# V matmuls in two pieces, V rows asked 14 tokens behind U rows, and front slabs of two tiles wider apart, in a hybrid decoder step

## The diff under test

`add_rows` is called twice per four tokens, once for each half of the 1,024 columns, each half after a different spread (every second one). LAG goes from 8 to 14; LEAD stays 12 and the rings stay eight slots. Tiles 2 and 3 begin 12 and 16 tokens earlier in the order, and their places from 34 on are stretched by 1.3, so that their slabs stand further apart; the choice for tile 3 has a pace of 0.94 for 0.87.

```diff
-BEGINS = (-128.0, 3.0, 118.0, 240.0)
-CHOOSE_PACE = (0.55, 0.58, 0.78, 0.87, 1.5)
+BEGINS = (-128.0, 3.0, 106.0, 224.0)
+STRETCH = (1.0, 1.0, 1.3, 1.3)
+CHOOSE_PACE = (0.55, 0.58, 0.78, 0.94, 1.5)
...
+def stretched(n, at):
+    return BEGINS[n] + min(at, 34.0) + max(at - 34.0, 0.0) * STRETCH[n]
+
 def slab_at(n, i, ct=0):
-    return begins(n) + _SLAB_AT[i] + CT * ct
+    return stretched(n, _SLAB_AT[i] + CT * ct)
 def front_at(n, name):
-    return begins(n) + _F_AT[name]
+    return stretched(n, _F_AT[name])
...
-LAG, LEAD = 8, 12
+LAG, LEAD = 14, 12
...
-    def add_rows(k):
+    def add_rows(k, h):
         n, s = where(k)
-        pe.wait_ge(sem("e_hz"), k // BATCH + 1)
-        pe.wait_ge(v_in[k % RV // BATCH], 16 * BATCH * (k // RV + 1))
-        if s == 0 and 0 < n < NT:
-            pe.wait_ge(sem("e_ff"), n)
+        if h == 0:
+            pe.wait_ge(sem("e_hz"), k // BATCH + 1)
+            pe.wait_ge(v_in[k % RV // BATCH], 16 * BATCH * (k // RV + 1))
+            if s == 0 and 0 < n < NT:
+                pe.wait_ge(sem("e_ff"), n)
         r, b = s // BATCH, acc(n)
-        for h in range(2):
-            for c in range(BATCH):
-                mm = pe.matmul(...)
-        mm.then_inc(sem("e_mm"), BATCH)
+        for c in range(BATCH):
+            mm = pe.matmul(...)
+        if h:
+            mm.then_inc(sem("e_mm"), BATCH)
...
         spread(k)
-        if k % BATCH == 0 and k >= LEAD:
-            add_rows(k - LEAD)
+        if k % 2 == 0 and k >= LEAD:
+            add_rows(k // BATCH * BATCH - LEAD, k % BATCH // 2)
     for k in range(T - LEAD, T, BATCH):
-        yield k + LEAD + 0.5
-        add_rows(k)
+        for h in range(2):
+            yield k + LEAD + 0.5 + 0.5 * h
+            add_rows(k, h)
```

More of the change, by code:

```diff
@@ L2294, in spread @@
         mm.then_inc(sem("e_xb"), 1)
-    def add_rows(k):
+    def add_rows(k, h):
         n, s = where(k)
-        pe.wait_ge(sem("e_hz"), k // BATCH + 1)
-        pe.wait_ge(v_in[k % RV // BATCH], 16 * BATCH * (k // RV + 1))
-        if s == 0 and 0 < n < NT:
-            pe.wait_ge(sem("e_ff"), n)
-        r, b = s // BATCH, acc(n)
-        for h in range(2):
-            for c in range(BATCH):
-                mm = pe.matmul(ps[32 * c:32 * c + 32, b + h, :], e["hz"][:, (k + c) % RH, ZW // 2 - r:ZW // 2 - r + 32],
-                               e["V"][:, (k + c) % RV, h * 512:(h + 1) * 512], start=(r == 0), stop=(r == count(n) // BATCH - 1))
-        mm.then_inc(sem("e_mm"), BATCH)
+        if h == 0:
[3 more added lines that the diff above has]
+                pe.wait_ge(sem("e_ff"), n)
+        r, b = s // BATCH, acc(n)
+        for c in range(BATCH):
+            mm = pe.matmul(ps[32 * c:32 * c + 32, b + h, :], e["hz"][:, (k + c) % RH, ZW // 2 - r:ZW // 2 - r + 32],
+                           e["V"][:, (k + c) % RV, h * 512:(h + 1) * 512], start=(r == 0), stop=(r == count(n) // BATCH - 1))
+        if h:
+            mm.then_inc(sem("e_mm"), BATCH)
     yield -1.0
```

## What the kernel has to compute

```python
def peer_ffn(x, wq, subkeys, u_tab, v_tab):
    ...
    expert = expert.reshape(T, PEER_HEADS * PEER_TOPK)      # 128 rows per token
    gate = gate.reshape(T, PEER_HEADS * PEER_TOPK).astype(x.dtype)
    ...
    def apply(blk):
        x_b, e_b, g_b = blk
        hpre = jnp.einsum('tkd,td->tk', u_tab[e_b], x_b)
        return jnp.einsum('tk,tkd->td', g_b * jax.nn.gelu(hpre, approximate=False), v_tab[e_b])
```

## The kernel as it stood

| | us |
|---|---|
| time, median of 3 runs | 2288.49 (2283.97 to 2292.6) |
| the profiled execution | 2286.35 |
| its span in the profile | 2284.6 |
| busy: TensorE (PE) | 1594.9 (70%) |
| busy: VectorE (DVE) | 1378.2 (60%) |
| busy: GpSimd (POOL) | 1009.6 (44%) |
| busy: ScalarE (ACT) | 370.4 (16%) |

### One profiled run, no edit

The page is one execution under the profiler, slowest core; times in us unless marked ns, Lnnn a source line. Parts: engine busy times, 40 slices in busy tenths (PEclk is TensorE's granted clock), DMA queues, the critical chain, the costliest instruction groups (busy, mean ns, idle before and its releaser), DMA issues. The chain is left out here.

```text
span 2284.6 us, 31986 instructions
## 1 busy us (share of the span) xinstructions
PE 1594.9 (70%) x12733; PEld 1018.0 (45%) x12757; DVE 1378.2 (60%) x2885; ACT 370.4 (16%) x681; POOL 1009.6 (44%) x1082
## 2 busy tenths in 40 slices
PE   7989877671588787469888745978785545555554
PEld 6878667671366555036655501656652001000000
DVE  0087943857555447876544678645457766676744
ACT  0033323111123112013311101223011001000000
POOL 0000002100465445556445555635555667677674
PEclk9999989896599989579998955979987567556556
DMA  5222085650799999989999999989999999999997
GB/s 148 74 56 65 19 227 152 204 185 24 293 381 398 398 401 400 389 313 389 400 398 400 400 384 345 360 310 390 398 389 390 373 358 403 404 385 398 389 393 274
DMA packets 269940, 711.54 MB, mean 311 GB/s; under 512 B 27011, under 2 KB 81758, under 8 KB 268762
## 3 DMA queue, kind: packets, MB, share of 16 engines
q0 software_dynamic: 151376, 553.01, 63.0%
q1 hardware_dynamic: 115768, 155.67, 20.0%
q10 hardware_dynamic: 2650, 0.85, 0.2%
HBM read 687.71 MB, written 21.82 MB: 311 GB/s over the span
## 5 line engine op out<-in xcount | busy, mean ns | idle before, releaser
L2240 DVE CUSTOM_DVE_ANT_0 arena<-arena,ps 128x1024 f32<-128x1024 f32 x520 | 634.5, 1220 | 531.9 <-PE ps L2293 290.0
L2178 POOL DMA_INDIRECT arena<-peer_v_dram,arena x520 | 493.6, 949 | 537.5 <-PE ps L2305 411.3
L2173 POOL DMA_INDIRECT arena<-peer_u_dram,arena x520 | 493.5, 949 | 287.0 <-issue 139.1
L2293 PE MATMUL ps<-arena 48*128 48x512 bf16 x1040 | 253.5, 481 | 443.1 <-DVE arena L2240 425.1
L1339 PE MATMUL ps<-arena 128*128 128x128 f32 (+1 forms) x3072 | 429.6, 298 | 96.8 <-DMA arena<-w_in_dram 29.4
L1339 PEld LDWEIGHTS ps<-arena 128*128 128x128 f32 x3072 | 394.0, 206 | 163.0 <-issue 117.0
L2305 PE MATMUL ps<-arena 128*32 128x512 f32 x2080 | 367.1, 841 | 6.6 <-DMA arena<-peer_v_dram,arena 6.6
L2293 PEld LDWEIGHTS ps<-arena 48*128 48x128 bf16 x1040 | 52.9, 96 | 665.5 <-DVE arena L2240 527.9
L392 PE MATMUL ps<-arena 128*128 128x260 f32 x960 | 212.8, 385 | 1.6 <-ACTq L476 1.6
L392 PEld LDWEIGHTS ps<-arena 128*128 128x128 f32 x960 | 183.3, 191 | 30.1 <-issue 1.7
L2274 ACT ACTIVATE arena<-arena 128x4 f32<-128x4 f32 x130 | 26.7, 205 | 931.1 <-DVE arena L2240 930.9
(11 more groups left out here) (337 smaller groups left out, 1757.2 us busy)
## 6 DMA issues: line engine op xcount, KB each, us to landing
arena<-w_in_dram SPq DMA_DIRECT2D x32, 1024.0 KB, 12.5
arena<-peer_wq_dram SPq DMA_DIRECT2D x32, 1024.0 KB, 14.9
arena<-w_out_dram SPq DMA_DIRECT2D x16, 1024.0 KB, 15.7
arena<-w_in_dram SPq DMA_DIRECT2D x30, 512.0 KB, 3.8
arena<-peer_u_dram,arena POOLq DMA_INDIRECT x520, 7.7
arena<-peer_v_dram,arena POOLq DMA_INDIRECT x520
arena<-w_branch_a_dram SPq DMA_DIRECT2D x8, 1024.0 KB, 17.3
arena<-w_branch_b_dram SPq DMA_DIRECT2D x8, 1024.0 KB, 16.1
```

Source lines behind the costliest of these rows:

```text
L2173: pool.indirect_dma_start(e["U"][:, k % RU, :], None, a["peer_u"][0], offsets(k)).then_inc(u_in[k % RU // UB], 16)
L2178: pool.indirect_dma_start(e["V"][:, j % RV, :], None, a["peer_v"][0], offsets(j)).then_inc(v_in[j % RV // BATCH], 16)
L2240: dve.tensor_tensor_reduce(u, u, ps[:, 0:2, :], 1.0, 0.0, ALU.mult, ALU.add, e["hp"][:, c:c + 1]).then_inc(sem("e_h"), 1)
L2293: mm = pe.matmul(ps[:, h, :], e["pick"][r, i, :], e["xp"][r, g % 2, :], start=True, stop=True)
```

## Expected

From the eleventh slice on, DMA engines limit most slices; only weak ones give time back. Of 38 to 60 us there, with 10 us charged for slabs, it took 35 us as gain: 2253 us, between 2212 and 2295.

## On the chip

Run time went up by 5.6%.

The change made the kernel slower: 2422.91 us (median of 10 runs, 2401.7 to 2434.89) against 2295.32 us for the kernel before (10 runs), a ratio of 1.0562, 95% interval 1.0521 to 1.0603. The forecast was 2253 us, within 2212 to 2295.

The account below looks back on a forecast made before the run.

Parts of the forecast that it names:

- the wait of POOL for V slots would nearly vanish, and U would run further ahead: Whole span: with V asked 14 behind, POOL's 411 us wait for V slots nearly vanishes and U requests run further ahead.
- the price of asking V late: TensorE, in order, waiting for V asked two or three tokens before use: nothing in the sum for 2253 us.
- the way to the slower end: TensorE waits for late V, holding spreads and front matmuls: 0.3 us on 130 batches, 2327 us; slower had chance 0.14.
- the weak slices: Slices from the twelfth to the thirty-ninth below 400 GB/s, lacking 67 us in sum; some 35 batches lie there.
- the gain of the halves: V block in halves of 1.82 us: 1.1 to 1.7 us a batch go away, 38 to 60 us in weak slices.
- The moved slabs: Same bytes, but their recurrences meet the choosing of the tile before on VectorE: charged 10 us.

## Looking back

### Why the prediction was wrong

**The main cause of the slower time: V is asked so late that it lands after TensorE is free for it.** With V asked 14 tokens behind U instead of 8, TensorE waits 275.4 us for V rows, against 6.6 us before. In its order the next spread (the matmuls that lay a token's x over 128 partitions for VectorE) stands behind that wait, and behind the spread the next product, the U slot that this product frees, and the next requests for U and V. Two runs show that the lag is the cause. With the changed kernel's lag set from 14 to 12 and nothing else, the time fell from 2422.91 to 2322.15 us, from 5.6% above the kernel before to 1.6%. The lag of 14 alone in the kernel before, with the V block whole, took 2483.4 us, 8.5% more.

The halves have a cost of their own that this lag hides. Their second half comes two spreads later than the whole block did, and only then are a batch's four V slots free. With the halves alone, V asked 8 tokens behind, the kernel went from 2289 to 2519 us: POOL's wait for V slots (the eight buffers of V rows) rose from 411 to 620 us, and since the next U request stands behind the V request in POOL's order, VectorE's wait for U rose from 231 to 614 us. A lag of 14 takes that block away (POOL's wait for V slots is 14.3 us in the changed kernel). So the change lengthened the life of a V slot at its freeing end and cut it too short at its asking end.

So the parts don't add up. With a lag of 8 the halves cost 10%; with 14 the changed kernel, with halves and slabs, is faster than the whole block at 14 (1.0562 against 1.0854), and in the timelines a half of 1.93 us stands between V's landing and the next spread and not a block of 3.64 us. That this is the reason was not tested by itself, as the slabs differ too.

**Right: the wait of POOL for V slots would nearly vanish, and U would run further ahead.** The first went from 411.3 to 14.3 us; for the second, VectorE's wait for U went from 230.8 us to none in the trace after. Wrong was what that is worth: VectorE's wait for spreads rose from 290.0 to 569.1 us, and POOL waited 581.0 us for VectorE to free U slots. A wait taken from an engine that is not the limit came back as another wait of the same engine.

**The step that failed: the price of asking V late.** The prediction saw the way to the slower end, V asked two or three tokens before use with TensorE waiting in order, but put it at nothing in the sum for 2253 us and, as a rival, at 0.3 us on each of 130 batches, 39 us. The trace after has 275.4 us in 101 waits, 2.1 us for each of the 130 batches, seven times that. Not all of it is lost time, since TensorE's wait for products before its spreads fell from 425.1 to 244.1 us; the loss of 128 us in the measured times is 1.0 us a batch. That V would be late could be estimated ahead: counted from the end of the product that frees the U slot, a V gather is asked 1.24 us after its U gather (0.94 us of issue and 0.30 us behind it) and U gathers took a median of 7.7 us from issue to landing on the page before, while the three spreads that TensorE then has left before it needs that V take about 2 us each when they aren't held up (1.94 us from one to the next at 2167.92 and at 2172.06 in the trace before). Nine microseconds do not fit behind six. In the turn read from the trace after, V landed 5.6 us after POOL began to ask, 1.95 us too late.

The Trainium skill, "DMA: Bandwidth & Descriptors", section "Anatomy of one DMA — SWDGE (gpsimd) path", gives a fit for one DMA issued by GpSimd, 2.0 us plus its bytes over 436 GB/s; by that the 512 KB gather would take an estimated 3.2 us, and in that turn V would have been in time by half a microsecond. The trace has 5.6 us, with other gathers in flight, and decides.

**Not foreseen: that the halves move the release of the slots.** The prediction counted the halves as a gain of 38 to 60 us in the weak slices (those in which the DMA rate falls short of 400 GB/s), by the time that the next spread no longer waits. It did not ask what the end of the block signals. With the whole, unhalved block put two spreads later the kernel took 2650.18 us; with halves whose second one ends where the whole block had stood, 2304.8 us. So it is the place of the release that costs, and the halving itself at most 0.7% (ratio 1.0072). In the changed kernel, with its lag of 14, this cost does not show: there POOL's wait for V slots is 14.3 us.

In the kernel with the halves alone, POOL stood 3.81 us at a V request whose slot was not free, and the next U request went out only behind it. The same section of the Trainium skill says that DMA engines do not wait on semaphores and that any such wait is on the sequencer that issues; the trace agrees, as these 3.81 us are idle time of POOL ahead of its request.

**Wrong size: the gain of the halves.** With the halves placed so that the slots come free at the old spread, they gave no time (ratio 1.0072, where 38 to 60 us in the weak slices were expected). The wait of VectorE for U fell by 167 us and its wait for spreads rose by 136 us. In the last part, behind the fronts, that kernel moved 395 GB/s over 200 us against 389 before, so there the DMA engines were near their limit either way. Whether the earlier need of V ate the gain in the weak slices (152.2 us of waits of TensorE for V) was not separated.

**The moved slabs**, charged at 10 us, show no effect that can be told apart with a lag of 8: against the kernel before, halves alone have a ratio of 1.1006 (1.0967 to 1.1046), halves and slabs 1.1036 (1.0974 to 1.1098). What the slabs do with a lag of 14, and what makes up the 1.6% that remains with 12, stay open; the traces only place it, as with a lag of 12 the first 312 tokens take 26 us longer than before and the others 5 us less.

### What to carry to other kernels

With a ring of fixed depth, write down for each slot who asks, when it lands, who frees it, and at which instruction; when the work that ends in the release is split and its last piece moves later, every slot lives longer, even if the pieces run no longer. Moving a request later in one engine's order cures a blocked queue only as far as the landing time, taken from the trace under load and added to the issues ahead of it, still fits before the consumer needs the data. Sums of waits did not rank these kernels (TensorE waited 182.5 us for V in a kernel of 2322 us, and 6.8 us in one of 2529 us). All of them move the same bytes, so compare instead how long each takes over the same tokens, stretch by stretch: that shows where the time went.

### What the runs showed of the hardware that was not expected

In the last part TensorE has almost only spreads and V matmuls. With the V block whole its granted clock there was 0.57 to 0.59 in the three kernels that have it whole, a mean between the two levels of 1.2 GHz (0.50) and 2.4 GHz; with halves it was 0.50, in all five kernels that have them. Why was not tested. A stretch of 200 us from the last part of the kernel before, of the changed kernel, of the kernel with halves whose second one stands where the whole block had stood, and of the kernel before with V asked 14 tokens behind alone, in this order (stretch, its length, busy us of PE, PEld, DVE, ACT, POOL, the granted clock, DMA share, GB/s):

```profile
2013.00:2213.00 200.00, 107.02 (x454) 19.02 (x446) 130.99 (x303) 8.87 (x26) 139.89 (x149) 0.59 1.01 389
```

```profile
2155.00:2355.00 200.00, 107.98 (x424) 15.42 (x424) 123.80 (x285) 6.97 (x23) 133.05 (x142) 0.50 0.99 373
```

```profile
2022.00:2222.00 200.00, 115.17 (x454) 16.31 (x450) 132.71 (x306) 9.99 (x27) 143.58 (x151) 0.50 1.02 395
```

```profile
2170.00:2370.00 200.00, 91.05 (x390) 17.86 (x386) 117.35 (x276) 8.10 (x23) 120.65 (x129) 0.59 0.95 338
```

The lower clock did not set the rate there: at 0.50 the halves with the old place of release moved 395 GB/s and the changed kernel with a lag of 12 moved 399, both above the 389 of the kernel before at 0.59, and the lag of 14 alone, at 0.59, moved 338.
